# Attention: both halves of a projection unit in one step, in twelve of a head's twenty steps

## What was changed

Before, every step of heads 0 to 6 has one half unit, and the first step of each query tile two. After, twelve steps have a whole unit and eight (1, 4, 7, 9, 11, 14, 16, 19) have none. The step in which a unit ends stays the same, but for the last unit, which ends in step 18 in place of 19.

```diff
+WHOLE_IN = {0: 0, 2: 1, 3: 2, 5: 3, 6: 4, 8: 5, 10: 6, 12: 7, 13: 8, 15: 9, 17: 10, 18: 11}
+
+
 def chunks_in(h, i):
 
-    if h == 7:
+    if h == 7 or i not in WHOLE_IN:
         return []
-    first = i + sum(STEPS[k][1] == 0 for k in range(i))
-    return [first, first + 1] if STEPS[i][1] == 0 else [first]
+    return [2 * WHOLE_IN[i], 2 * WHOLE_IN[i] + 1]
```

## The computation

```python
def moba_mixer(h, w_qkv, w_o):
    qkv = (h @ w_qkv).reshape(B, S, 3, N_HEADS, HEAD_DIM)
    q, k, v = rope(qkv[:, :, 0], pos), rope(qkv[:, :, 1], pos), qkv[:, :, 2]
    ...
    k_mean = jnp.mean(kb, axis=3)                  # one mean key for each block of 256
    gate = jnp.einsum('bhsd,bhnd->bhsn', q, k_mean)
    _, sel = lax.top_k(jnp.where(past, gate, NEG_INF), 3)
    # softmax over the selected past blocks and the own block (causal), times the values
    ...
    return out @ w_o
```

## The kernel as it stood

| | before |
|---|---|
| time, median of 3 runs | 1778.75 us (1778.25 to 1779.29) |
| time of the profiled execution | 1776.96 us |
| span of its slowest core | 1775.4 us |
| busy: TensorE matmul / VectorE / ScalarE / GpSimd | 95% / 71% / 56% / 10% |
| chain that ended last | TensorE 84%, VectorE 7%, issue 4%, ScalarE 3%, DMA 2% |

### One profiled run, no edit

One profiled execution on the slowest core, in us unless ns is written; L12 is line 12 of the kernel. 1 busy time (PEld: TensorE's weight loads), 2 busy tenths in 40 slices (PEclk: granted clock), 3 DMA queues, 4 the chain that ended last, 5 costly groups with the idle time before them and its releaser, 6 DMA issues.

```text
span 1775.4 us, 30207 instructions; the slowest of 8 cores (1769.9 to 1775.4 us)
## 1 busy us (share of the span) xinstructions
PE 1684.4 (95%) x9632; PEld 828.7 (47%) x9632; DVE 1257.8 (71%) x2048; ACT 996.4 (56%) x1719; POOL 181.5 (10%) x233
## 2 busy tenths in 40 slices
PE   5999999999999999999889999998799999999996
PEld 1454445444444444444456654664344444444442
DVE  4366526529996289973888887886689972699836
ACT  3752284228883078852366652665479850588723
POOL 0011101100000000000232221231000000000000
PEclk9999999999999999999999999999899999999998
DMA  8545544722212322242023242333022223222305
GB/s 216 108 60 85 101 88 60 115 52 36 37 29 33 52 36 43 35 98 35 1 57 59 57 68 43 52 58 58 1 48 36 33 34 49 39 45 33 48 10 190
DMA packets 45545, 103.99 MB, mean 59 GB/s; under 512 B 3728, under 2 KB 16016, under 8 KB 44752
## 3 DMA queue, kind: packets, MB, share of 16 engines
q0 software_dynamic: 23040, 68.17, 24.0%
q1 hardware_dynamic: 22352, 33.90, 7.1%
HBM read 159.59 MB, written 10.62 MB: 96 GB/s over the span
## 4 chain that ended last, share of the span: by engine, by line
PE 84%; DVE 7%; issue 4%; ACT 3%; DMA 2%; DVEq 0%; ACTq 0%; SPq 0%
PE pb L713 17%; PE pair L713 17%; PE pair L733 10%; PE pb L733 7%; PE pair L640 6%; PE pair L675 4%; PE pb L789 4%; PE pair L626 4%; PE pb L830 2%; PE pb L626 2%; PE pair L866 2%; PE pb L890 2%; PE pb L593 2%; PE pb L675 2%; DVE yT L1178 1%
## 5 line engine op out<-in xcount | busy, mean ns | idle before, releaser
L713 PE MATMUL pb<-yT,wslot 128*128 128x512 bf16 x1408 | 311.7, 379 | 1.0 <-DVE yT L1178 0.9
L713 PE MATMUL pair<-yT,wslot 128*128 128x512 bf16 x1408 | 311.4, 379 | 0.0
L1246 DVE SCALAR_TENSOR_TENSOR tu<-au,cst,tu 128x512 f32<-128x512 f32 x352 | 263.0, 747 | 16.4 <-ACT tu L1008 4.2
L1246 DVE SCALAR_TENSOR_TENSOR tg<-ag,cst,tg 128x512 f32<-128x512 f32 x352 | 262.3, 745 | 5.3 <-ACT tg L1008 4.9
L1053 ACT ACTIVATE pT<-pair 128x1024 bf16<-128x1024 f32 (+1 forms) x160 | 149.0, 937 | 128.8 <-PE pair L866 128.1
L713 PEld LDWEIGHTS pb<-yT,wslot 128*128 128x128 bf16 x1408 | 137.7, 98 | 167.9 <-issue 2.4
L713 PEld LDWEIGHTS pair<-yT,wslot 128*128 128x128 bf16 x1408 | 137.8, 98 | 166.0
L1419 POOL DMA_DIRECT2D wslot<-wts x148 | 83.3, 564 | 1251.6 <-PE pb L713 621.8
L924 ACT ACTIVATE sqb<-hT 128x512 bf16<-128x512 f32 x132 | 77.4, 622 | 216.0 <-DVE hT L1254 86.6
L1003 ACT ACTIVATE ag<-pair 128x512 f32<-128x512 f32 x88 | 52.7, 599 | 149.7 <-PE pair L713 149.3
L789 PE MATMUL pb<-yT,wslot 128*128 128x512 bf16 x512 | 126.4, 379 | 10.5 <-DVE r L1291 9.3
(11 more groups left out here) (137 smaller groups left out, 2386.3 us busy)
## 6 DMA issues: line engine op xcount, KB each, us to landing
wslot<-wts POOLq DMA_DIRECT2D x84, 512.0 KB, 5.4
wslot<-wts POOLq DMA_DIRECT2D x40, 256.0 KB, 3.8
wslot<-wts POOLq DMA_DIRECT2D x24, 352.0 KB, 4.3
hT<-xT SPq DMA_DIRECT2D x8, 1024.0 KB, 9.9
mrep<-maskrows SPq DMA_DIRECT2D x16, 384.0 KB, 8.9
outT<-hT SPq DMA_DIRECT2D x3, 2048.0 KB, 6.9
mrep<-maskrows SPq DMA_DIRECT2D x8, 512.0 KB, 6.1
wxd<-wts POOLq DMA_DIRECT2D x8, 352.0 KB, 8.7
```

Source lines behind the costliest of these rows:

```text
L713: mm = e.matmul(pb[bank], lhsT=wu[:, k, b, :], rhs=yT[:, k, ts(tt)], start=k == 0, stop=k == 7)
L1246: e.scalar_tensor_tensor(out=t[:, i, :], in0=a[:, lo:lo + 512], scalar=cw(l, chunk, k), in1=t[:, i, :], op0=ALU.mult, op1=ALU.add).then_in ...
```

## On the chip

The edit hardly moved the run time (+0.31%).

| | before | after |
|---|---|---|
| median of all executions | 1778.16 us | 1784.36 us |
| median of comparable executions | 1778.1 us (17) | 1782.4 us (16) |
| lowest | 1776.84 us | 1778.42 us |
| ratio of the means of comparable executions | | 1.0031 (95%: 1.0018 to 1.0043) |
| profiled execution, span of its slowest core | 1776.96, 1775.4 us | 1778.42, 1776.9 us |

The change is slower by 0.31% in the mean, about 5.5 us. The profiled execution is the fastest one measured of the change, so it shows less than the typical loss. The last row of single cores tells the kind of loss: the typical core lost 1.5 us, the slow ones 5, and the slowest core is the metric.

The account below looks back on a forecast made before the run. TensorE was taken to have the most to do, nearly all of a head's 40 us. Terms of -0.9, +0.6 and +0.65 us gave about +0.35 per head, +2.5 over seven heads: 1781 us, range 1773 to 1789.

Parts of the forecast that it names:

- gain in step 19: Last unit's second half, moved to step 18, fills TensorE's 0.86 us wait for VectorE's gate chain: -0.9 us per head.
- The loss in step 7: Without a half, TensorE waits for VectorE's mask and the 0.86 us half comes after: +0.5 to +0.85 us per head.
- The loss in step 2: With less work ahead, TensorE is ready about 979.2, before the normalization it needs ends at 979.76: +0.6 us per head.
- the others were neutral: Light steps of a head other than 2, 7 and 19: claimed to look neutral, no size given.
- The sum of the terms: Per head -0.9 + 0.6 + 0.65, about +0.35 us; over the seven heads with projections +2.5 us.
- The strongest way to the other side: VectorE's slack between block rows absorbs both losses; 0.9 us gain in seven heads stays: 1772.5 us; chance of faster 0.27.

Follow-up runs that it names:

- control: The kernel before, with the later heads' weight loads issued only behind the mask rows: 1777.41 us, ratio to the kernel before 0.9996 (0.9986 to 1.0006).

## Afterwards

### Why the prediction was right in direction and time, and short in size

The forecast was 1781 us, 2.5 us slower than before, in a range of 1773 to 1789; the measured ratio of the means, 1.0031, is 5.5 us slower. The way was right, though "same" had been given a little more chance (0.38) than "slower" (0.35). Three terms were forecast, a gain in step 19 of a head and losses in steps 2 and 7, and each was found within 0.15 us. That their sum came within 3 us of the total is luck in part: the seven heads give about half of the forecast 2.5 us, and the rest lies outside the forecast steps: late transfers, which it did not name, are the part of it that was shown.

**The main cause: the step that was left empty in front of a mask.** With whole units in twelve steps, step 7 of a head has no projection matmuls, and TensorE stands 1.34 us until VectorE has masked that step. Before, it stood 0.74 us there for a bank, and then the half ran while VectorE masked. When only that one half was put back, and all else of the change kept, the time was that of the kernel before (ratio 1.0001, 0.9991 to 1.0011, against 1.0031), and the seven heads were 4.3 us shorter on an undisturbed core. It is the largest single loss; the gain pays for most of it and of step 2, and late mask rows, below, turn the balance.

**The gain, forecast as 0.9 us a head: right.** The last unit's second half moved in front of the selection transposes and filled the 0.86 us that TensorE had waited there. Alone, that move shortened a head from 41.43 to 40.54 us, on one core. On the seven others late masks took the gain back, in whole or in part.

**The loss in step 7, forecast as 0.5 to 0.85 us: right.** Measured 0.61 us a head (41.58 with the change, 40.97 with the half back).

**The loss in step 2, forecast as 0.6 us: nearly right.** With less work in front of them, the values of step 2 wait until VectorE has normalized the query tile before. The forecast let all eight value matmuls wait for the normalization that ends last; in the trace after, only the second four do. Up to the values of step 3 the whole units cost 0.50 us (9.45 us from the transposes, against 8.95 with the last half alone moved). All empty steps other than 7 together cost 0.43 us a head (40.97 against 40.54), so the others were neutral, as forecast.

**The sum of the terms: too large.** A head grew by 0.15 us (41.43 to 41.58), not by 0.35. Over seven heads with seven gains and seven losses that is 1.0 us; the long stretch from the first to the last selection transposes grew by 2.1 to 2.3 us with one gain less in it, so by 1.2 to 1.4 us with all seven.

**That VectorE's slack would not absorb the losses: right.** The strongest way to the other side was that the slack between block rows takes up both losses and the gain alone stays, 1772.5 us. But the long stretch grew from 322.9 to 325.2 us on undisturbed cores, and from 322.9 to 325.0 with the weight loads kept out of the masks' way, on a core that waited for no transfer.

**What no term of the sum held: late mask rows, and the clock behind them.** Each head's mask is written to memory and read back to all partitions while the next weights are loaded. With the last half gone from behind the transposes, the values of step 6 need the mask sooner: 15.3 us after the transposes instead of 15.7 (14.8 with that move alone). The cores on which VectorE waited over 1 us for the rows went, in one profiled execution each, from one to four (seven with that move alone). On one of the four, TensorE waited 2.03 us for them in step 6, the granted clock fell to 0.50 some 0.3 us later, and the 1.01 us of the empty step 7 came at that level. The four cores with late rows took 329.6 to 331.3 us in the seven heads instead of 325 (1.6 us of that, on two of them, for a fall of the clock at the first transposes). The metric is the slowest of eight cores, so a few such cores decide it: the median core lost 1.5 us, the 90th percentile 5.0.

That late rows are a part of the loss was shown by loading the weights behind them. Then no core of the change waited for mask rows in the seven heads, the slowest core took 326.8 us there instead of 331.3, the executions lay between 1780.0 and 1781.7 us instead of 1778.4 and 1793.3, and the change was 1.0014 of the kernel before instead of 1.0031; the kernel before gained nothing clear of noise from it (0.9996, 0.9986 to 1.0006). Against that control some 2.5 of about 5.5 us went and 3 stayed, each a difference of ratios that is known to about 2 us.

The 3 us that stayed are not the schedule alone: late rows had moved into the eighth head, behind the last transposes. There VectorE waited for them 1.1 to 4.8 us on seven cores, in the control 0.2 to 2.2 us. From the last transposes to the end the cores took 562.6 us (median of eight) against 560.3 in the control, with more of the time at the lower clock; with the loads as they were, the same part took 556.8 us with the change and 559.3 before.

**What stays open.** What the schedule alone costs the whole kernel is not shown. On the least disturbed core of each profiled execution it costs nothing: 1769.7 us with the change, 1768.4 with late loads as well, 1769.9 before. What the seven heads lose comes back behind the last transposes (555.6 us from there with the change, 557.9 before, on these cores); 0.9 us of that is the seventh gain, the other 1.4 were not traced, and one core each is thin evidence. And the slowest executions of the change were not traced: their slow cores show a lower mean clock (1792 us at 0.982 beside 1769 at 0.992 in one execution), which fits several late masks, but was not seen.

### What to carry to other kernels

A projection half that seems to be mere filler hides the wait of the step in which it stands; before moving it, look step by step at which engine's result the emptied step then waits for. Work moved in front of a handoff also shortens the time that the handoff's transfer has: check how much slack that transfer has on every core, not only on the one whose trace you read. Where the slowest of eight cores is the metric, ask of each change what it does to the unlucky core; the median core can gain 4 us (1769.45 against 1773.7 with the last half alone) while the kernel's time does not move.

### What the runs showed of the hardware

Behind a single wait of 1.9 to 2.1 us, TensorE was granted 0.50 some 0.2 to 0.5 us later, on three cores of the change and on one with the half back in step 7. It does not always happen: a wait of 2.31 us stands in front of the first selection transposes on every core, and behind it the clock fell on two of eight cores before and on four after. Behind the 1.34 us of step 7 alone, in every head of an undisturbed core, it stayed at 1.00.

A broadcast read of mask rows slows beside weight loads of the same core: in one head, a 64 KB read behind one of 512 KB landed in 5.3 to 8.5 us without them and in 9.0 to 11.7 us with them, over eight cores.
